# Seven products in place of eight for the state-space projections of a streaming step

## The diff under test

The 19 SSD slabs behind the first (B and C of groups 1 to 3, x and z of all four) are computed with `slab_products`, in the same sequence of slabs as the LRU and mixing stages. GpSimd forms the weight sums of each; VectorE and ScalarE take the products out of the banks. The sums of the token quarters are formed right behind the norm, into space of their own. The groups are unrolled. ScalarE's silu of z is applied to rows that VectorE has put together. The loads and stores of the sample streams' states, which stay in GpSimd's queue, stand between the weight sums, and the store of the cumulated decays moves from GpSimd's queue to ScalarE's. Buffers are laid out anew. The core of the diff:

```diff
-        SLABS, LRU_SLABS, POOL_SUMS = 48, 16, 18
+        FIRST_LRU, FIRST_MIX, POOL_SUMS, SLABS = 20, 36, 38, 68
...
-        order = ([(kind, 2 * g + h) for g in range(GROUPS) for kind in ("xl", "gy") for h in range(2)] +
+        order = ([t for g in range(GROUPS) for t in [("bc", g)] + [(kind, 2 * g + h) for kind in ("x", "z") for h in range(2)]] +
+                 [(kind, 2 * g + h) for g in range(GROUPS) for kind in ("xl", "gy") for h in range(2)] +
                  turns(("gate_m", "out_m")) + turns(("gate_r", "out_r")))
...
+        T1 = quad(RH)
+        s1_ssd = v3(slot[2][:, 0:1024], HK)
+        s2_ssd, s4_ssd = v3(under.take(1024), HK), v3(under.take(1024), HK)
+        parts_ssd = [under.take(HT) for _ in range(3)] + [rh.take(HT) for _ in range(2)]
...
+        first_rooms, later_rooms, lru_rooms = (2, 3, 6, 7, 0, 1, 4), (2, 3, 4, 5, 0, 1, 6, 7), (0, 1, 4, 5, 6, 7)
+        gate_rooms = (0, 1, 7, 2, 3, 0, 1)
+        for g in range(GROUPS):
+            holder = {}
+            for m in range(1 if g == 0 else 0, 4):
+                for n in range(NP):
+                    hold(5 * g + m, n, first_rooms[n] if g == 0 else later_rooms[(NP * m + n) % 8])
+            last_holder = dict(holder)
+            for n, b in enumerate(gate_rooms):
+                hold(5 * g + 4, n, b)
...
-            pool.wait_ge(proj_done, 42)
-            minus(xb12, xb12, xb11, 1)
-            minus(x2, xb22, xb12, 2)
+            pool.wait_ge(n_evac, 4 + 12)
+            minus(T1, xb12, xb11, 1)
+            minus(x2, xb22, T1, 2)
             minus(x4, xb21, x2, 3)
-            slab_sums(0, (0,))
-            store_h(KC - 4, 0)
-            store_h(KC - 3, 1)
-            slab_sums(0, (1,))
+            minus(x3, x2, xb11, 4)
+            for g in range(GROUPS):
+                for v in range(5 * g + 1, 5 * g + 5):
...
+                    slab_sums(v, range(4))
+                    if v == 2:
+                        pool.wait_ge(dt_tr, 1)
+                        for j in range(4):
+                            load_h0(j, j)
+                if g < GROUPS - 1:
+                    slab_sums(5 * g + 5, range(4))
+                    for j in range(4):
+                        store_h(4 * g + j, j)
+                        stored(4 * g + j)
+                        load_h0(4 * g + 4 + j, j)
...
                 act.wait_ge(y_done, 4 * g + 1)
-                for m in range(6):
-                    to_padded(10 * g + m, 6 * g + m, m)
-                    if first and m == 0:
-                        history()
-                    if m:
-                        silu(m - 1)
-                    if first and m == 2:
-                        time_steps()
+                if g == 0:
+                    to_padded(0)
+                    history()
+                    to_padded(1)
+                    silu(0)
+                    act.wait_ge(dt_part, 1)
+                    act.wait_ge(t_ready, 1)
+                    A(halves(xnT)[0][1], T1, ACT.Copy).then_inc(t_moved, 1)
+                    silu(1)
+                    parts_out(1)
+                    time_steps()
+                else:
+                    parts_out(v0)
+                    parts_out(v0 + 1)
+                    silu(0)
+                    silu(1)
+                parts_out(v0 + 2)
+                silu(2)
+                silu(3)
+                if g:
+                    decays()
+                parts_out(v0 + 3)
+                silu(4)
                 silu(5)
-                for m in range(6, 10):
-                    act.wait_ge(proj_done, 10 * g + m + 3)
-                    A(Y[:, 4 * g + m - 6, :], banks[m % 2][:, 0:T], ACT.Silu).then_inc(proj_free, 1)
-                    if m == 7:
-                        act.wait_ge(seg_ready, g + 1)
-                        A(decay, decay, ACT.Exp)
-                        A(growth, growth, ACT.Exp).then_inc(exp_done, 1)
+                gate(0)
+                parts_out(v0 + 4)
+                if g == 0:
+                    decays()
+                gate(1)
...
+                if g == 0:
+                    conv_block(0, 3)
+                    conv_block(1, 4)
+                    dve.wait_ge(dt_part, 1)
+                    V.tensor_copy(dt4, banks[4][:, 0:T]).then_inc(dt_sel, 1)
+                    time_steps()
+                else:
+                    conv_quads(v0)
+                    conv_block(0)
+                    conv_block(1)
+                conv_quads(v0 + 1)
+                conv_block(2)
+                conv_block(3)
+                if g == 0:
+                    dve.wait_ge(dt_tr, 1)
+                    V.tensor_copy(tokcol, v3(banks[5][:, 0:320], 10)).then_inc(tok_ready, 1)
+                    dve.wait_ge(tok_ready, 1)
+                else:
+                    decays(g)
+                conv_quads(v0 + 2)
+                conv_block(4)
+                conv_block(5)
+                quads_first(v0 + 3, *z_rows(g, 0, hi))
+                quads_last(v0 + 3, *z_rows(g, 0, lo))
...
+                quads_first(v0 + 4, *z_rows(g, 1, hi))
+                quads_last(v0 + 4, *z_rows(g, 1, lo))
...
+            def product(v, n, stationary, moving):
+                b = bank_of[v, n]
+                if v < FIRST_LRU and v % 5 == 4 and n in (3, 4):
+                    pe.wait_ge(aux_evac, 5 * (v // 5) + n - 2)
+                elif used_by[v, n] is not None:
+                    evicted(*used_by[v, n])
+                elif v < 5:
+                    before_first_group(b)
+                elif v <= FIRST_LRU:
+                    after_group(v // 5 - 1, b)
+                elif b in (2, 3):
+                    pe.wait_ge(l_sig, KC + 2)
+                bank = product_bank(v, n)
+                for k in range(HK):
+                    last = mm(bank, stationary[:, k, :], moving[:, k, :], start=(k == 0), stop=(k == HK - 1))
+                last.then_inc(products, 1)
...
+            def slab_products(v, between=lambda n: None):
+                kind, i = order[v]
+                s1, s2, s4 = sums(v)
+                (a11, a21), (a12, a22) = blocks(v)
+                rhs, q2, q3, q4 = {"out_m": (Y, y2, y3, y4), "out_r": (H, y2, y3, y4)}.get(kind, (xnT, x2, x3, x4))
+                (b11, b12), (b21, b22) = halves(rhs)
+                at, summed = (4 * (v - 1), pool_sums) if v < POOL_SUMS else (4 * (v - POOL_SUMS), dve_sums)
+                if kind in ("out_m", "out_r") and i == 0:
+                    pe.wait_ge(l_done, GROUPS + 1)
+                    pe.wait_ge(t_ready, 8 if kind == "out_m" else 12)
+                if kind == "bc":
+                    pe.wait_ge(side_loaded, 16 * i + 16)
+                pe.wait_ge(slab_loaded[v % 2], slab_at(v))
+                product(v, 0, a11, b11)
+                between(0)
+                if v == 1:
+                    pe.wait_ge(t_ready, 4)
+                    b12 = T1
+                elif v == 2:
+                    pe.wait_ge(t_moved, 1)
+                pe.wait_ge(summed, at + 1)
+                product(v, 1, s1, b12)
+                between(1)
+                pe.wait_ge(summed, at + 2)
+                product(v, 2, s2, q2)
+                between(2)
+                pe.wait_ge(summed, at + 3)
+                product(v, 3, s4, b22)
+                between(3)
+                pe.wait_ge(summed, at + 4)
+                product(v, 4, a21, q3)
+                between(4)
+                product(v, 5, a12, b21)
+                between(5)
+                product(v, 6, a22, q4)
...
+                v0 = 5 * g
+
+                def hook(after, work):
+                    return lambda n: work() if n == after else None
+
+                if g == 0:
+                    first_bc()
+                    slab_products(1, hook(1, dt_sum))
+                    slab_products(2, hook(2, dt_columns))
+                else:
+                    for v in range(v0, v0 + 3):
+                        slab_products(v)
+                slab_products(v0 + 3)
...
-                pe.wait_ge(slab_loaded[1], 32 * g + 32)
-                group_slab(8, slab[1])
-
-                pe.wait_ge(aux_evac, 3 * g + 3)
+                slab_products(v0 + 4)
+
```

More of the change, by code:

```diff
@@ L132, in hybrid_stream_step @@
         hT0 = rs.take(512)
+        pst = v3(rs.take(512), 4)
         rh = Region(RH, 6144)
@@ L138, in hybrid_stream_step @@
         cbm = v3(rh.take(NT * 128), NT)
-        pst = v3(rh.take(512), 4)
-        ytmp = [rh.take(T) for _ in range(2)]
-        ysq = [rh.take(T) for _ in range(2)]
+        xsT = v3(rh.take(4 * T), 4)
+        ytmp = [raw[j][:, 0:T] for j in range(2)]
+        carried = acc[0][:, 128:T]
+        ysq = [acc[1][:, 0:T], rh.take(T)]
         rl = Region(3 * SLABF, 3 * SLABF)
@@ L183, in sums, with hold, held @@
         def sums(v):
+            if v < FIRST_LRU:
+                return s1_ssd, s2_ssd, s4_ssd
             return (s1_lru, s2_lru, s4_lru) if v < POOL_SUMS else (s1_mix[v % 2], s2_mix, s4_mix)
         def parts(v):
```

(219 more changed lines are left out.)

242 lines of the change are left out of this document (65 added, 177 removed).

## The computation

```python
xn = _rms_norm(x, lp['g_mix'])
proj = xn @ lp['w_in']
z, xbc, dt_raw, gate_y, x_lru, gate_m, gate_r = jnp.split(proj, [OFF_Z, OFF_XBC, OFF_DT, OFF_GY, OFF_XL, OFF_GM], axis=-1)
xbc, sconv_new = _causal_conv(xbc, sconv0, lp['conv_m_w'], lp['conv_m_b'])
xbc = jax.nn.silu(xbc)
xs, bm, cm = jnp.split(xbc, [SSM_INNER, SSM_INNER + SSM_GROUPS * SSM_STATE], axis=-1)
...
y_ssm, ssm_new = _ssd(xs, dt, -jnp.exp(lp['a_log']), bm, cm, ssm0)
y_ssm = _rms_norm((y_ssm + d_skip * xs) * jax.nn.silu(z), lp['g_ssm'])
o_m = y_ssm @ lp['w_out_m']
...
mixed = jax.nn.sigmoid(gate_m) * o_m + jax.nn.sigmoid(gate_r) * o_r
x = x + mixed @ lp['w_o']
x = x + _hier_moe(...)
```

## The kernel as it stood

| | before |
|---|---|
| median of three runs | 2820.34 us |
| profiled execution, span | 2820.5 us |
| PE busy | 2709.6 us (96%) |
| DVE busy | 924.6 us (33%) |
| ACT busy | 406.6 us (14%) |
| POOL busy | 314.3 us (11%) |
| PE in the chain that ended last | 85% |
| DMA in the chain that ended last | 10% |

### One profiled run, no edit

One profiled execution on the slowest core, in us unless ns is written; L12 is line 12 of the kernel. 1 busy time (PEld: TensorE's weight loads), 2 busy tenths in 40 slices (PEclk: granted clock), 3 DMA queues, 4 the chain that ended last, 5 costly groups with the idle time before them and its releaser, 6 DMA issues.

```text
span 2820.5 us, 39275 instructions
## 1 busy us (share of the span) xinstructions
PE 2709.6 (96%) x16595; PEld 2124.0 (75%) x16595; DVE 924.6 (33%) x1735; ACT 406.6 (14%) x806; POOL 314.3 (11%) x200
## 2 busy tenths in 40 slices
PE   8999999999999999999999989999998999998998
PEld 5666565699999999999998866665555665555687
DVE  3444343456877444544430020111100110101312
ACT  2212120222222000000001120000000000000412
POOL 0010000245656000200010000000000000000000
PEclk9999999999999999999999999999999999999999
DMA  5654344333442333333346349999999999999631
GB/s 149 188 152 131 115 145 130 93 97 100 125 127 93 117 120 120 120 120 117 108 132 226 101 195 390 432 430 428 429 427 429 428 427 428 430 423 425 224 120 45
DMA packets 228202, 637.17 MB, mean 226 GB/s; under 512 B 10361, under 2 KB 199313, under 8 KB 208317
## 3 DMA queue, kind: packets, MB, share of 16 engines
q1 hardware_dynamic: 214226, 605.81, 56.4%
q0 software_dynamic: 10864, 27.57, 3.2%
q10 hardware_dynamic: 3014, 2.38, 0.3%
HBM read 616.18 MB, written 30.04 MB: 229 GB/s over the span
## 4 chain that ended last, share of the span: by engine, by line
PE 85%; DMA 10%; DVE 3%; issue 1%; ACT 1%; SPq 0%; DVEq 0%; POOL 0%; ACTq 0%; POOLq 0%
PE bank L1684 31%; PE bank L1582 14%; PE bank L1860 13%; DMA arena<-in_w_exp_up_dram 10%; PE bank L1823 6%; PE bank L1937 6%; PE bank L1778 6%; PE bank L1879 4%; PE bank L1648 0%; DVE arena L1168 0%; DVE arena L1385 0%; PE bank L1532 0%; PE bank L1737 0%; PE bank L1736 0%; DMA arena<-expert_rows 0%
## 5 line engine op out<-in xcount | busy, mean ns | idle before, releaser
L1684 PEld LDWEIGHTS bank<-arena 128*128 128x128 f32 x5376 | 875.9, 190 | 10.3 <-issue 5.8
L1684 PE MATMUL bank<-arena 128*128 128x192 f32 x5376 | 878.5, 326 | 4.5 <-issue 3.7
L1860 PE MATMUL bank<-arena 128*64 128x256 f32 x4096 | 464.2, 387 | 55.3 <-DMA arena<-in_w_exp_up_dram 36.5
L1860 PEld LDWEIGHTS bank<-arena 128*64 128x64 f32 x4096 | 302.8, 140 | 217.4 <-DMA arena<-in_w_exp_up_dram 43.3
L1582 PE MATMUL bank<-arena 128*128 128x384 f32 x1248 | 408.1, 489 | 1.1 <-DVE arena L1160 1.1
L1582 PEld LDWEIGHTS bank<-arena 128*128 128x128 f32 x1248 | 237.9, 191 | 168.9 <-issue 3.7
L1879 PE MATMUL bank<-arena 128*64 128x512 f32 x1024 | 226.8, 595 | 11.6 <-DVE arena L1426 11.6
L655 POOL TENSOR_TENSOR arena<-arena 128x1024 f32<-128x1024 f32 x72 | 191.4, 2659 | 153.9 <-DMA arena<-in_w_in_dram 140.2
L1823 PEld LDWEIGHTS bank<-arena 128*128 128x128 f32 x1536 | 176.5, 193 | 20.0 <-issue 20.0
L1823 PE MATMUL bank<-arena 128*128 128x128 f32 x1536 | 183.6, 278 | 1.6 <-DVEq L1403 1.6
L1420 DVE TENSOR_TENSOR arena<-arena,bank 128x256 f32<-128x256 f32 x32 | 13.5, 421 | 520.8 <-PE bank L1860 520.8
(11 more groups left out here) (341 smaller groups left out, 1672.6 us busy)
## 6 DMA issues: line engine op xcount, KB each, us to landing
arena<-in_w_exp_up_dram SPq DMA_DIRECT2D x32, 4096.0 KB, 19.5
arena<-in_w_exp_down_dram SPq DMA_DIRECT2D x32, 4096.0 KB, 18.8
arena<-in_w_in_dram SPq DMA_DIRECT2D x48, 2048.0 KB, 8.3
arena<-in_w_exp_gate_dram SPq DMA_DIRECT2D x16, 4096.0 KB, 27.9
arena<-in_w_exp_gate_dram SPq DMA_DIRECT2D x32, 2048.0 KB, 23.7
arena<-in_w_out_m_dram SPq DMA_DIRECT2D x8, 2048.0 KB, 8.3
arena<-in_w_out_r_dram SPq DMA_DIRECT2D x8, 2048.0 KB, 8.5
arena<-in_w_o_dram SPq DMA_DIRECT2D x8, 2048.0 KB, 9.4
```

The source lines that it names most:

```text
L1684: last = mm(bank, stationary[:, k, :], moving[:, k, :], start=(k == 0), stop=(k == HK - 1))
L1860: last = mm(banks[2 * x + i][h * SLOTS:(h + 1) * SLOTS, 0:FF // 2], xe[:, k, x * SLOTS:(x + 1) * SLOTS], wk[:, h * (FF // 2):(h + 1) * (FF ...
```

## On the chip

Run time went down by 0.67%.

The kernel after takes 2802.66 us (median of four runs, 2797.72 to 2803.34) against 2820.87 us before: a ratio of 0.9933 with a 95% interval of 0.992 to 0.9946, 18 us less.

What follows compares the result with a forecast made beforehand. PE was taken as the bound of the state-space stage: 46 - 8 - 16 - 6 + 6 = 22 us less, up to 30 with shorter waits; forecast 2794 us, between 2771 and 2816 us.

Steps and rivals of the forecast that it cites:

- in case the waits were shorter: Whole kernel: if VectorE and PE wait less than estimated, up to 30 us less instead of 22 us.
- The saving of 46 us: State-space stage, PE: nineteen slabs of two blocks each fall from 20.7 to 18.3 us, 46 us less.
- One premise: Later stages run a slab's products in 18.3 us although VectorE convolves the same number of blocks beside it.
- The opening: Start of the state-space stage: VectorE must finish the time steps before taking out the first slab, 8 us of waiting.
- Four microseconds a group at the last z slab: Each group: VectorE scales x and weights decays before taking out the last z slab; PE waits, 16 us in all.
- the slowing by GpSimd: VectorE's about eight additions per slab: 0.35 us reading a bank, 1.51 us with both operands in SBUF while GpSimd is busy.
- The lower clock behind the waits: PE behind its waits: matmuls run slower, four taking 2.08 us instead of 1.13 us; 6 us allowed.
- The token sums: Last group's state steps: token sums no longer stand there, where a wait and its slow stretch lie; 6 us back.
- The later stages shift as a whole: Stages behind the state-space stage: all move earlier together, since expert weights are loaded only after the mixing stage.

## Review

### Why the prediction held, and which of its sizes were off

The forecast was 2794 us, 26 us less; measured were 2802.66 us, 18 us less. The direction and the mechanism were right, the time lies in the range, and two of the sizes on the losing side were too small. The prediction's own sum was 22 us; it forecast 4 us more in case the waits were shorter, and they were longer.

**Main cause of the measured outcome.** The products save 45 us on PE, which is the path, and 36 us of that are lost because GpSimd's sums hold up VectorE, which must take products out of PE's banks before PE can go on. With the sums of groups 1 to 3 moved from GpSimd to VectorE the kernel took 2767.01 us, 36 us less, although VectorE then had 25.7 us of sums of its own in a group; with seven eighths of each sum left out it took 2762.7 us; with the same sums on GpSimd in pieces of a quarter 2776.88 us.

**The saving of 46 us** (19 slabs, each from 20.7 to 18.3 us) was right. A slab took 18.4 us, and with the sums moved to VectorE the second group, from its predecessor's state steps to its own, took 117 us instead of the 129.6 us that it took before the change (139.22 to 268.79 us). One premise was off: the pace was read in stages where VectorE was said to convolve the same number of blocks, but in the LRU stage it convolves four blocks beside four slabs, here six beside five.

**The opening, estimated at 8 us of waiting**, was nearly right. PE waited 5.86 us there, and the 16 matmul records behind the wait took 5.37 us instead of 2.6 us, 8.6 us together (the 2.8 us of slow matmuls are counted again below, with the clock). But the reason was only half seen. VectorE's time steps end late because GpSimd sums a slab beside them: a copy of 16 columns takes 1.2 us there instead of 0.17 us, a scaling of 32 x 384 takes 2.4 us instead of 0.35 us. With seven eighths of the sums left out the wait was 0.94 us.

**Four microseconds a group at the last z slab**, 16 us in all, was the term that was mis-sized, and the place was right for one group only. PE's waits in the four groups, without the opening, came to 4.1, 5.6, 7.1 and 5.6 us, 22.4 us. Group 0 waited 4.11 us behind its last z slab, as was said. Groups 1 to 3 waited one slab earlier, ahead of the token-order step, 4.75 to 5.18 us, with smaller waits before that, one of them for GpSimd's own sums (1.23 us); with the slow matmuls behind them they lost 7.0 to 8.4 us each. The step that failed is how the slowing by GpSimd was priced. The rows of before showed an addition with both operands in SBUF at 1.51 us on the mean while GpSimd was busy (0.36 us where it is not held up), and the prediction counted this for the few additions of the scheme alone. It holds for the copies, scalings and multiply-adds between SBUF and SBUF as well, and by waiting, not by work: the convolutions' copies, scalings and multiply-adds, which had stood beside an idle GpSimd before, grew by 27 us in a group (six copies from 1.0 to 8.2 us, six more from 1.0 to 7.4 us, six scalings from 3.1 to 11.1 us, eighteen multiply-adds from 11.6 to 17.4 us). VectorE's busy time in a group went from 51 to 98.6 us, of which about 36 us were waiting and 11 us the additions of the scheme: with the sums on VectorE and these 25.7 us taken off, it was 62.2 us. The trace of before already held a row that says so. In the LRU stage, where GpSimd forms sums, a copy of four columns took as long as a sum:

```profile
L1266 DVE COPY arena<-arena 128x4 f32<-128x4 f32 x1 | 2.3, 2295 | 0.0
```

The traces here agree: copies went from 0.16 to 1.37 us, an addition with one input in a bank stayed at 0.353 us, and cutting GpSimd's instructions to a quarter cut the copies' mean to 0.51 to 0.69 us.

**The lower clock behind the waits, allowed for with 6 us**, was too small as well. In the stretch behind the wait ahead of group 1's token-order step (241.6 to 248 us) the mean granted clock was 0.62, so part of it ran at 1.2 instead of 2.4 GHz. The slow matmuls cost 2.8 us in the opening, 1.7 us ahead of group 0's states and 2.0 to 2.3 us in each later group, 11 us in all. They went with the waits: with the sums moved to VectorE, PE no longer waited for its additions in groups 1 to 3, and the granted clock of the second group was 1.00 instead of 0.97.

**The token sums, counted at 6 us back,** gave 10 us. The stretch from group 3's states to the LRU stage's row sums went from 61.11 to 50.98 us; besides the wait of 2.35 us and the slow matmuls behind it, a wait of 3.71 us between the LRU stage's first products went, which the prediction had not counted; a new wait of 2.18 us ahead of them stands against it.

**The later stages shift as a whole**, as was said: PE was 19.7 us earlier at the LRU stage's row sums (568.23 against 587.92 us) and 19.45 us earlier at the first matmul of the output projection (1442.30 against 1461.75 us), and the span was 19.4 us shorter.

**Together:** 46 us saved, 28 us of waiting (24 were allowed), 11 us of slow matmuls (6 were allowed) and 10 us back (6 were counted) make 17 us less. That the return came out 4 us larger than counted was luck, and hid a part of the two terms that were too small. The other 2 to 3 us of the span's 19.4 us lie mostly in the kernel before: short waits of 1.1 us at the starts of its groups, and eight blocks of its third group that took 84.52 us instead of 82.83 us.

### What to carry to other kernels

When GpSimd takes over elementwise work, price it in VectorE's time too: each of VectorE's copies, scalings, multiply-adds and additions between SBUF and SBUF, however small, can wait until GpSimd's instruction ends, here 0.16 us of copying that took 2.3 us. Where VectorE releases what the bounding engine waits for, it can be faster to give VectorE the work (25.7 us of sums in place of some 36 us of waiting in a group), or to cut GpSimd's instructions short as long as GpSimd itself keeps up. "The other engine has time" holds only if the two do not wait for each other; a group of tiny instructions with a mean far above their size is the row to look for.

### What was not expected of the hardware

The means of VectorE's rows hide which instructions wait. In the second group the first two multiply-adds of a convolution rose only from 0.644 to 0.804 us on the mean, the third from 0.646 to 1.302 us, the copy of three columns from 0.162 to 1.373 us, while the copies of eight times three columns (L1152, L1159) stayed at 0.17 us. The single instructions show that this lies in where they stand and not in their form. Over the four groups (33 to 543 us) each of the eleven multiply-adds of a convolution that began while a sum of GpSimd was under way took 2.61 to 2.63 us (0.64 us where none was), and each of the fourteen such scalings 2.50 to 2.57 us (0.49 us). The copies of eight times three columns stand right behind a copy that has waited, and start as the sum ends, before the next one begins; one that did not, at 307.27 us just ahead of a sum, took 3.14 us. The 27 additions reading a bank that began beside a sum took 0.34 us on the mean, as elsewhere.

The waiting goes both ways. In the kernels with changed sums, where no instruction of VectorE overlapped it, a sum of GpSimd of 128 x 128 took 0.455 us, one of 128 x 256 took 0.724 us and one of 128 x 1024 took 2.36 us. That is 0.27 us for 128 columns and, as an estimate from these numbers, 0.19 us for each instruction, so four pieces cost about 0.5 us more than a whole sum. The means over the SSD stage were higher, 0.634, 0.843 and 2.51 us; beside VectorE's additions of 128 x 1024 a piece took 1.71 us. In pieces, the eight sums that GpSimd forms in a row behind the stores and loads of the states took 25.04 us, 3.13 us each, instead of 20.28 us, 2.54 us each, against 2.6 us that PE needs for a product: that is what made PE wait for the sums when they were cut.
